# A hybrid GLA and differential-attention step on eight cores: when w_out and the residual rows are loaded, and where the last output rows are projected

**Profile.** The page is one execution under the profiler, slowest core; times in us unless marked ns, Lnnn a source line. Parts: engine busy times, 40 slices in busy tenths (PEclk is TensorE's granted clock), DMA queues, the critical chain, the costliest instruction groups (busy, mean ns, idle before and its releaser), DMA issues.

```text
span 300.1 us, 5035 instructions; the slowest of 8 cores (294.6 to 300.1 us)
## 1 busy us (share of the span) xinstructions
PE 220.9 (74%) x1621; PEld 113.6 (38%) x1621; DVE 169.0 (56%) x321; ACT 134.6 (45%) x225; POOL 84.6 (28%) x106
## 2 busy tenths in 40 slices
PE   0006105799989999999859997999898497798720
PEld 0003102375444544545424453445444244454300
DVE  0011407954484245649997677547866255756675
ACT  0054025633571364465723443627565218855304
POOL 8700000000000422335866256417451102511100
PEclk9999999799999999999997999999999779899965
DMA  6999999999980478411931776969539504203403
GB/s 145 214 163 161 213 236 160 154 248 186 220 118 0 49 93 87 91 37 35 158 53 38 84 197 93 197 93 199 89 50 147 85 8 163 113 3 110 173 0 140
DMA packets 28410, 36.04 MB, mean 120 GB/s; under 512 B 4893, under 2 KB 21472, under 8 KB 28384
## 3 DMA queue, kind: packets, MB, share of 16 engines
q0 software_dynamic: 20032, 17.33, 44.1%
q1 hardware_dynamic: 8352, 18.38, 21.4%
HBM read 47.26 MB, written 5.77 MB: 177 GB/s over the span
## 4 chain that ended last, share of the span: by engine, by line
PE 47%; DMA 26%; DVE 12%; issue 6%; ACT 5%; POOL 3%; DVEq 0%; ACTq 0%; SPq 0%; POOLq 0%
PE psb L534 45%; DMA arena<-wlr 16%; DMA arena<-wout 6%; DMA arena<-s 3%; DMA yp<-arena 2%; PE psb L773 1%; POOL arena L1299 1%; DVE arena L1228 1%; DVE arena L1149 1%; DVE arena L1261 1%; DVE arena L1001 1%; ACT arena L830 1%; ACT arena L972 1%; DVE arena L1281 1%; DVE arena L1266 1%
## 5 line engine op out<-in xcount | busy, mean ns | idle before, releaser
L534 PE MATMUL psb<-arena 128*128 128x512 bf16 (+7 forms) x1365 | 205.2, 306 | 68.0 <-ACT arena L814 22.2
L534 PEld LDWEIGHTS psb<-arena 128*128 128x128 bf16 (+2 forms) x1365 | 99.1, 100 | 167.4 <-issue 99.2
L957 ACT ACTIVATE arena<-psb 128x1024 bf16<-128x1024 f32 x32 | 32.5, 1033 | 24.9 <-PE psb L534 24.9
L1295 POOL DMA_DIRECT2D arena<-win x6 | 5.4, 910 | 89.1 <-PE psb L534 89.1
L1001 DVE TENSOR_TENSOR arena<-arena 128x512 f32<-128x512 f32 x24 | 14.7, 687 | 16.9 <-ACT arena L823 16.8
L773 PE MATMUL psb<-arena 128*128 128x129 bf16 x256 | 20.7, 226 | 3.5 <-ACT arena L957 3.0
L1344 POOL TENSOR_TENSOR arena<-arena 128x512 f32<-128x512 f32 x12 | 16.9, 1412 | 13.7 <-DVE arena L1123 13.7
L1328 POOL TENSOR_TENSOR arena<-arena 128x512 bf16<-128x512 f32 (+1 forms) x12 | 14.2, 1196 | 23.1 <-DVE arena L1109 23.1
L773 PEld LDWEIGHTS psb<-arena 128*128 128x128 bf16 x256 | 15.3, 100 | 10.4 <-issue 10.4
L995 DVE TENSOR_TENSOR arena<-arena 128x1024 bf16<-128x1024 f32 x3 | 3.7, 1218 | 26.2 <-DMA arena<-xT 26.2
L874 ACT CAST arena<-psb 128x512 bf16<-128x512 f32 x12 | 7.0, 586 | 21.1 <-PE psb L534 21.0
(11 more groups left out here) (108 smaller groups left out, 220.8 us busy)
## 6 DMA issues: line engine op xcount, KB each, us to landing
arena<-win POOLq DMA_DIRECT2D x7, 1024.0 KB, 46.1
arena<-xT SPq DMA_DIRECT2D x6, 1024.0 KB, 13.2
arena<-wmod POOLq DMA_DIRECT2D x6, 1024.0 KB, 21.2
arena<-xtm SPq DMA_DIRECT2D x6, 512.0 KB, 3.7
arena<-wout POOLq DMA_DIRECT2D x2, 1024.0 KB, 14.7
yp<-arena SPq DMA_DIRECT2D x4, 512.0 KB, 3.0
ndk<-arena SPq DMA_DIRECT2D x4, 256.0 KB, 3.0
ndv<-arena SPq DMA_DIRECT2D x4, 256.0 KB, 4.9
```

The source lines that it names most:

```text
L534: return nc.tensor.matmul(out, lhsT=lhsT, rhs=rhs, start=start, stop=stop)
L957: a.activation(out=E[n % 4], in_=psb2(it), func=AF.Exp, scale=SCALE_ATT).then_inc(EV[it][0], 1)
```

**Starting point.**

| what | value |
|---|---|
| median of 3 runs | 302.09 us (301.3 to 303.59) |
| the profiled execution: time, span of the slowest core (core 0) | 301.23 us, 300.1 us |
| spans of the eight cores | 294.6 to 300.1 us |
| busy: TensorE (PE), VectorE (DVE), ScalarE (ACT), GpSimd (POOL) | 220.9, 169.0, 134.6, 84.6 us |
| chain that ended last, by engine | PE 47%, DMA 26%, DVE 12%, issue 6%, ACT 5% |
| of it, DMA of w_out | 6% |
| DMA w_out, 2 issues | 1024.0 KB each, 14.7 us to landing |
| DMA of x rows for the residual, 6 issues | 512.0 KB each, 3.7 us to landing |

**Computes.**

```python
sh, sc, gt = adaln_params(c, w_mod[l], b_mod[l])          # gt: the gate of the residual
h = rmsnorm(xs, norm_gain[l]) * (1.0 + sc[:, None, :]) + sh[:, None, :]
gq, gk, gv, g_f, g_b, dq, dk, dv, gate = project(h, w_in[l], w_gla_alpha[l], b_gla_alpha[l])
o_gla, _, _ = gla_bidirectional(gq, gk, gv, g_f, g_b, state_gla_fwd[:, l], state_gla_bwd[:, l])
dq = apply_axial_rope(dq, rope_tables); dk = apply_axial_rope(dk, rope_tables)
k_all = jnp.concatenate([cache_diff_k[:, l], dk], axis=1)
v_all = jnp.concatenate([cache_diff_v[:, l], dv], axis=1)
o_diff = diff_attention(dq, k_all, v_all, lam)            # softmax(q1 k1) v - lam softmax(q2 k2) v
xs = xs + gt[:, None, :] * merge_heads(o_gla, o_diff, gate, gla_head_gain[l], diff_head_gain[l], lam_init, w_out[l])
y_sample = rmsnorm(xs, final_gain)
# the prompts go through the same, without a cache, without rotary and with c_ctx
```

**Patch.**

- w_out is loaded in two halves by rows of w_out (its first four 128-row blocks, then the other four) instead of by columns. Each half lies in the place of one `hT` block and is issued when the last `G` or `dv` item of that block has been computed (`H_LAST`). The order of `G` and `dv` is changed, so that `G` of tile 3, the last item that reads block 0, is the 18th of the 24 and that of tile 5, the last that reads block 1, stays the 24th; `dv` 4 to 7 come later than before, and with them the load of the last block of w_mod for `gr`.
- The six rows of x are loaded at once into six buffers `xn`, over the whole zone of the weight buffers, behind the last `gr`, the last `G` and w_out. The gated projection goes to two buffers `yt`, and is added to `xn` in place. No row waits for a store.
- Two of the four `gr` items come later among the attention jobs (after the sixth and seventh instead of the third and fourth); the transposes `ot` of the sample's heads come one job earlier; the output rows 4 and 5 are projected amid the last three jobs instead of behind them.

```diff
--- before.py
+++ after.py
@@ -132,8 +132,8 @@
     o += spread(main, side)
 
 
-    main = [[("G", 0, T)] for T in range(6)] + [[("dv", T)] for T in (8, 0, 9, 1, 10, 2, 11, 3, 4, 5, 6, 7)]
-    main += [[("G", 1, T)] for T in range(6)]
+    main = [[("G", 0, T)] for T in range(6)] + [[("dv", T)] for T in (8, 0, 9, 1, 10, 2, 11, 3)]
+    main += [[("G", 1, T)] for T in range(4)] + [[("dv", T)] for T in (4, 5, 6, 7)] + [[("G", 1, T)] for T in (4, 5)]
 
     def post(T, half):
         return [[("hs", T, half)], [("hs", T + 1, half)], [("hp", T, half)], [("hp", T + 1, half)], [("ot", T, half)], [("ot", T + 1, half)]]
@@ -153,15 +153,16 @@
 
     rest = steps[9:]
     for n, i_nb in enumerate(((0, 0), (1, 0), (0, 1), (1, 1))):
-        rest[n].append(("gr",) + i_nb)
+        rest[n if n < 2 else n + 3].append(("gr",) + i_nb)
 
     for h in range(3):
         n = 6 * h + 6
         rest[n] = rest[n] + [("hs", "s", h)]
         rest[n + 1] = rest[n + 1] + [("hp", "s", h)]
-        rest[n + 3] = rest[n + 3] + [("ot", "s", h)]
-    o += spread(rest, ends)
-    o += [("hs", "s", 3), ("op", 4), ("op", 5), ("hp", "s", 3), ("ot", "s", 3)]
+        rest[n + 2] = rest[n + 2] + [("ot", "s", h)]
+    o += spread(rest[:21], ends)
+    o += rest[21] + [("op", 4)] + rest[22] + [("op", 5)] + rest[23]
+    o += [("hs", "s", 3), ("hp", "s", 3), ("ot", "s", 3)]
     o += [("oq", 4), ("oq", 5), ("fs", 4), ("fs", 5), ("fn", 4), ("fn", 5)]
     return o
 
@@ -370,8 +371,8 @@
 
         z4 = zone(24 * 1024)
         wbuf = [z4.take([128, 8, 512], BF16) for _ in range(3)]
-        t = again(z4, 16 * 1024)
-        xn = [t.take([128, D], F32) for _ in range(2)]
+        t = again(z4)
+        xn = [t.take([128, D], F32) for _ in range(6)]
 
         z5 = zone(33 * 1024)
         gqT = z5.take([128, 2, 768], BF16)
@@ -386,7 +387,7 @@
         E = [t.take([128, 2, 512], BF16) for _ in range(4)]
         t = again(z5, 9 * 1024)
         od2 = t.take([128, 2, 4, 128], F32)
-        xt = [t.take([128, D], F32) for _ in range(2)]
+        yt = [t.take([128, D], F32) for _ in range(2)]
         t = again(z5, 21 * 1024)
         junk2 = [t.take([128, 512], F32) for _ in range(2)]
         ogb = [t.take([128, 512], BF16) for _ in range(2)]
@@ -497,6 +498,8 @@
             else:
                 e.wait_ge(sem("frsA"), n - 4)
 
+
+        H_LAST = [max((it for it in ORDER if it[0] in ("G", "dv") and it[-1] // 4 == b), key=lambda it: WHERE[it]) for b in range(2)]
 
         STORES = [it for it in ORDER if it[0] in ("dp", "dv") and it[1] < 4]
         SNO = {it: i for i, it in enumerate(STORES)}
@@ -969,7 +972,7 @@
                         A.wait_ge(sem("fsq"), NTH[it] - 1)
                     if NTH[it] > 2:
                         row_root_done(A, NTH[it] - 2)
-                    a.activation(out=junk3, in_=xn[T % 2], func=AF.Square, scale=D ** -0.5, accum_out=fss[T % 2]).then_inc(sem("fsq"), 1)
+                    a.activation(out=junk3, in_=xn[T], func=AF.Square, scale=D ** -0.5, accum_out=fss[T % 2]).then_inc(sem("fsq"), 1)
                     if T >= 4:
                         A.wait_ge(sem("fsq"), NTH[it])
                         A.wait_ge(sem("yn"), NTH[it] - 2)
@@ -1251,25 +1254,23 @@
                     T = it[1]
                     n = ONO[T]
                     ii = 0 if T < 4 else 1
-
-                    V.wait_ge(*MM[last("G")])
-                    if n > 2:
-                        V.wait_ge(sem("d_y%d" % (T % 2)), 16 * ((n - 1) // 2))
                     V.wait_ge(*EV[last("gr")])
+
+                    V.wait_ge(*MM[("go", 2)])
                     for nb in range(2):
                         V.wait_ge(sem("op_done"), 2 * (n - 1) + nb + 1)
-                        ins = v.tensor_tensor(out=xn[T % 2][:, nb * 512:(nb + 1) * 512], in0=psb(it, nb), in1=gt_bc[ii][:, nb * 512:(nb + 1) * 512],
+                        ins = v.tensor_tensor(out=yt[n % 2][:, nb * 512:(nb + 1) * 512], in0=psb(it, nb), in1=gt_bc[ii][:, nb * 512:(nb + 1) * 512],
                                               op=ALU.mult)
                     ins.then_inc(EV[it][0], 1)
                     V.wait_ge(*EV[it])
-                    V.wait_ge(sem("d_xt%d" % (T % 2)), 16 * ((n + 1) // 2))
-                    v.tensor_tensor(out=xn[T % 2], in0=xn[T % 2], in1=xt[T % 2], op=ALU.add).then_inc(sem("yadd"), 1)
+                    V.wait_ge(sem("d_x%d%d" % (T // 2, T % 2)), 32)
+                    v.tensor_tensor(out=xn[T], in0=xn[T], in1=yt[n % 2], op=ALU.add).then_inc(sem("yadd"), 1)
                 elif k == "oq":
                     T = it[1]
                     V.wait_ge(sem("yadd"), ONO[T])
                     for nb in range(2):
                         V.wait_ge(sem("oq_done"), 2 * NTH[it] - 1 + nb)
-                        y_ = xn[T % 2][:, nb * 512:(nb + 1) * 512]
+                        y_ = xn[T][:, nb * 512:(nb + 1) * 512]
                         ins = v.tensor_tensor(out=y_, in0=y_, in1=psb(it, nb), op=ALU.add)
                     ins.then_inc(EV[it][0], 1)
                 elif k == "fn":
@@ -1278,7 +1279,7 @@
                     V.wait_ge(sem("d_fg"), 16)
 
                     for c0, c1 in ((0, D),) if T < 4 else ((0, D // 2), (D // 2, D)):
-                        v.scalar_tensor_tensor(out=xn[T % 2][:, c0:c1], in0=xn[T % 2][:, c0:c1], scalar=frs[T % 2], in1=fgain[:, c0:c1],
+                        v.scalar_tensor_tensor(out=xn[T][:, c0:c1], in0=xn[T][:, c0:c1], scalar=frs[T % 2], in1=fgain[:, c0:c1],
                                                op0=ALU.mult, op1=ALU.mult).then_inc(sem("yn"), 1)
 
 
@@ -1371,11 +1372,11 @@
                     for t_ in range(4):
                         p.memset(cv1[t_][:, :, 128:130], 1.0).then_inc(sem("cvs"), 1)
                         p.dma_start(out=cv1[t_][:, :, 0:128], in_=cv_d[t_ * 128:(t_ + 1) * 128, :].rearrange("p (h v) -> p h v", h=4)).then_inc(sem("d_cv"), 16)
-                if it == last("G", 1):
+                if it in H_LAST:
                     G_.wait_ge(*MM[it])
-                    for nb in range(2):
-                        p.dma_start(out=woutb[:, :, nb * 512:(nb + 1) * 512],
-                                    in_=wout_d[:, nb * 512:(nb + 1) * 512].rearrange("(k p) n -> p k n", p=128)).then_inc(sem("d_wout"), 16)
+                    b = H_LAST.index(it)
+                    p.dma_start(out=woutb[:, 4 * b:4 * b + 4, :],
+                                in_=wout_d[b * 512:(b + 1) * 512, :].rearrange("(k p) n -> p k n", p=128)).then_inc(sem("d_wout"), 16)
 
 
         def sp():
@@ -1429,23 +1430,25 @@
                     S_.wait_ge(*MM[("go", 2)])
                     S_.wait_ge(sem("d_ns"), 32)
                     q.dma_start(out=fgain, in_=fgain_d.partition_broadcast(128)).then_inc(sem("d_fg"), 16)
-                    for T in range(2):
-                        q.dma_start(out=xt[T], in_=xtm_d[T * 128:(T + 1) * 128, :]).then_inc(sem("d_xt%d" % T), 16)
-                elif k == "op" and it[1] < 4:
-                    T = it[1]
-                    S_.wait_ge(sem("yadd"), ONO[T])
-                    q.dma_start(out=xt[T % 2], in_=xtm_d[(T + 2) * 128:(T + 3) * 128, :]).then_inc(sem("d_xt%d" % (T % 2)), 16)
+                elif it == last("gr"):
+
+                    S_.wait_ge(*MM[last("G")])
+                    S_.wait_ge(*MM[it])
+
+                    S_.wait_ge(sem("d_wout"), 32)
+                    for T in range(6):
+                        q.dma_start(out=xn[T], in_=xtm_d[T * 128:(T + 1) * 128, :]).then_inc(sem("d_x%d%d" % (T // 2, T % 2)), 16)
                 elif k == "fn":
                     T = it[1]
                     if T < 4:
                         S_.wait_ge(sem("yn"), NTH[it])
-                        q.dma_start(out=yp_d[T * 128:(T + 1) * 128, :], in_=xn[T % 2]).then_inc(sem("d_y%d" % (T % 2)), 16)
+                        q.dma_start(out=yp_d[T * 128:(T + 1) * 128, :], in_=xn[T]).then_inc(sem("d_y%d" % (T % 2)), 16)
                     else:
                         for hf in range(2):
                             S_.wait_ge(sem("yn"), 4 + 2 * (T - 4) + hf + 1)
                             c0 = hf * D // 2
                             q.dma_start(out=ys_d[(T - 4) * 128:(T - 3) * 128, c0:c0 + D // 2],
-                                        in_=xn[T % 2][:, c0:c0 + D // 2]).then_inc(sem("d_y%d" % (T % 2)), 16)
+                                        in_=xn[T][:, c0:c0 + D // 2]).then_inc(sem("d_y%d" % (T % 2)), 16)
             for T in range(2):
                 S_.wait_ge(sem("d_y%d" % T), 64)
             S_.wait_ge(sem("d_ns"), 32)
```

**Effect.** The edit cost 1.6% of the run time.

The changed kernel took 306.43 us (median of 4, 305.65 to 308.19), the kernel before 301.69 us beside it. The ratio is 1.0165, with a 95% interval of 1.0119 to 1.0212: slower by 1.65%, or 5.0 us. The forecast was 294.7 us. The spans of the eight cores, 294.6 to 300.1 us before, are now 301.4 to 304.5 us.

A forecast was written before the change was run, and what follows sets the result against it. TensorE was taken to set the pace, standing at w_out and at the end. The sum was 302.1 - 6.4 (w_out) - 2 (end) + 1 (waits for GpSimd's roots) = 294.7 us, range 290.8 to 299.5.

The forecast's parts named there:

- the bunching: Among the last attention jobs: denser posts and earlier transposes may make TensorE wait for GpSimd's roots, 1 us back.
- The wait for w_out: Before the first output row: TensorE's idle 4.04 us and slower matmuls behind it, worth 4.0 + 2.4 = 6.4 us.
- The end: Last head gated 5.5 us after its root; rows 4 and 5 amid the last jobs were to gain 2 us.
- strongest way to slower: x rows late behind w_out hold VectorE and attention accumulators; TensorE loses 8 us, about 306 us; slower overall 0.04.

**Why the prediction was wrong.**

The change was forecast to save 7.4 us, to 294.7 us; it cost 5.0 us, to 306.4 us. **The main cause is the order of work, and in it the bunching of the prompts' posts and output rows into 21 of the last 24 attention jobs: with only their spreading over all 24 jobs put back, the kernel was 6.0 us shorter (ratio to before 0.9966 instead of 1.0165).** The table has all parts of the sum. The first is what was left of the change when the others were put back, the others were put back one at a time, and each is known to within 1 to 2 us:

| part of the change | forecast | measured |
|---|---|---|
| w_out in halves, six x rows in six buffers, two later gates | -6.4 us | -7.7 us (alone: ratio 0.9744) |
| order of `G` and `dv` | nothing | +3.7 us (put back: 1.0043) |
| posts spread over 21 jobs, transposes a job earlier | +1 us | +6.0 us for the spreading; transposes no measurable effect |
| sample's rows 4 and 5 amid the last jobs | -2 us | +2.3 us (put back: 1.009) |

They add up to 4.3 us; the whole measured 5.0 us.

- **The wait for w_out was worth about what was forecast, 6.4 us, in the cores that set the time.** TensorE had stood 4.0 us for it in three cores (1.5 to 2.6 us in the others), and then, in core 0, ran 20 matmuls in 6.32 us instead of 3.94. With the two orders left as before, the halves, the buffers and the later gates brought the kernel to 294.4 us, and in those three cores, the slowest before, the first gated row began 6.4 to 7.3 us earlier. The first half had been expected 15 to 20 us earlier; it went out 11.4 us earlier, and that was enough. What was not counted is that the step bought its earlier first half with another order of `G` and `dv`, and that this wasn't needed: with the old order w_out was in time too.
- **The order of `G` and `dv` was taken to be free. This step failed first: it was put at nothing and cost 3.7 us.** An accumulator bank (PSUM) of `dv` is read by ScalarE alone. A bank of `G` is read by ScalarE's tanh and then by VectorE's product, so it comes free later. Four `G` items moved in among the GLA tiles, where VectorE had a mask of 1.92 us to do for a tile. TensorE's waits for VectorE there rose from about 1.2 to 3.5 us in core 1: 1.1 us more for a `G` product and 1.2 us more for a mask that stood behind one. The granted clock fell to 0.66 in 200 to 210 us (0.66 to 0.84 over the cores, 1.00 in all of them before and with this order put back), and the last `G` came 4.9 us later. So the first output row, freed from its wait, started at the same time as before. This was to be read ahead of time from who reads a bank and what VectorE does there; I had looked at the loads alone. The Trainium skill, in "Perfetto Trace Analysis" (Optimizing Tensor Performance, Matmuls), asks to rotate through PSUM banks so that the reading of one overlaps the next group's matmuls. The kernel rotates through eight, and the trace adds to the rule: TensorE still stood 1.14 us, since the bank that came round was one whose second reader was late.
- **The bunching was seen as a risk and sized at 1 us; it is 6.0 us. This is the term that turned the sign.** Three norms of heads fell into neighbouring jobs. Each passes from ScalarE's squares to VectorE's sum, GpSimd's root (1.04 us) and VectorE's gating, with two buffers between. Packed closer, a prompt tile's sum came ahead of that of the sample's head, so the root that TensorE needed first was GpSimd's second, and 4.1 us passed from the first sum to the first gating, against 2.3 us with the posts spread; the transposes came two jobs behind. TensorE stood 3.8 us there, and 5.3 us in all in 250 to 270 us, against 1.4 to 2.2 us in the cores before. Behind that wait the matmuls ran at a lower clock, 20 in 5.6 us instead of 3.9. I priced the wait and not the clock behind it, although the wait for w_out had shown just that pair. With the posts spread again TensorE's waits for gated heads ahead of the last job's end fell from 8.8 to 2.5 us; the stretch from the first gated row to that end was 6.6 us shorter and the stretch behind it 1.5 us longer. That the order of the roots alone makes up the 6.0 us is not shown. Moving the transposes a job later didn't help (ratio 1.0181): the long wait moved to the next transpose, and though TensorE's waits for gated heads fell from 8.8 to 5.5 us in all, the granted clock was lower and the time no better.
- **The end was priced from the wrong side: 2 us were counted as gained, 2.3 us were lost.** The 5.5 us between the last head's root and its gating did go: from the start of the last job's products to the gating it was 11.4 us on average before, and 5.9 us after. The 28 matmuls are 6.4 us of TensorE, and in the last jobs they filled hardly any idle time, as the forecast itself said. It still counted a gain of 2 us, from a sum delayed by a norm. With the posts spread over 24, moving the rows (and the transposes a job earlier) delayed the last job by 6.3 us on average (273.1 to 279.4), and the stretch from its start to the gating shrank by 3.1 us. TensorE had been idle behind the last job, waiting for the head; in that idle time the 28 matmuls had cost nothing.
- **The forecast's strongest way to slower did not happen:** the x rows, late behind w_out, were to hold up VectorE and with it TensorE for 8 us. That its time, 306 us, came true is chance. The first x row arrived 5.5 us after its issue and VectorE stood 1.47 us for it in core 1; TensorE did not wait. The delay came from the order of the work, not from a load.

The clock has a part in two of the three losses. The Trainium skill, in "TensorE: Matmul & The Clock Gate" (HAM oscillation), describes a kernel whose TensorE waits for DMA and then starts each batch at half the clock; this trace agrees as to the pattern (20 matmuls in 5.6 us instead of 3.9 in core 4, which was granted 0.69 in those 10 us) and shows it behind waits for VectorE. How much of the 3.7 and the 6.0 us is the wait and how much the clock was not measured apart. Nor were the halves, the six buffers and the later gates timed one by one: the 7.7 us is theirs together.

**What to carry to other kernels.**

When a change makes a load earlier and also moves the work around to let it, price the two apart: here the loads, with their buffers and the two later gates, were worth 7.7 us and needed none of the other moves, which cost 12 us. Before items are packed closer, follow one chain over its engines, see which chain each engine takes first, and count the jobs that TensorE has between its start and the item that needs its end. In this kernel a TensorE wait of some 4 us cost its own length and about half of that again in clock (2.4 us behind 4.0, 1.7 us behind 3.8). Work that an engine does while it waits for the last chain anyway is free, and should not be pulled ahead of that chain's start.

**What the runs showed of the hardware.**

Short waits close together were followed by a low clock, as a long one was. In core 1 no wait of TensorE for VectorE in 185 to 200 us was longer than 1.4 us, 3.5 us in all, the last two (1.4 and 1.1 us) with only 0.61 us of matmuls between them; 200 to 210 us was then granted 0.66. With the old order of `G` and `dv` it was 1.00. The wait of 3.8 us later on was followed by a stretch of 10 us at 0.58. In cores 0, 2, 4 and 6 the same two stretches had 0.72 to 0.84 and 0.65 to 0.77. I had thought of the low clock as the price of a long wait for a load only.
